# A first stage with the w_mod blocks as stationary operands instead of as moving ones

**Profile.** The page is one execution under the profiler, slowest core; times in us unless marked ns, Lnnn a source line. Parts: engine busy times, 40 slices in busy tenths (PEclk is TensorE's granted clock), DMA queues, the critical chain, the costliest instruction groups (busy, mean ns, idle before and its releaser), DMA issues.

```text
span 2386.2 us, 33542 instructions
## 1 busy us (share of the span) xinstructions
PE 2277.7 (95%) x13860; PEld 1996.9 (84%) x13860; DVE 1686.1 (71%) x2348; ACT 1215.1 (51%) x1591; POOL 278.7 (12%) x328
## 2 busy tenths in 40 slices
PE   7999999899889999999999998989999899999997
PEld 3788888778789999998899998978888688888886
DVE  4786554535778888876666656569888886688887
ACT  2322222343654454455544445557677666577775
POOL 0010100120000110100000002236000112350000
PEclk9999999899999999999999999989999989899999
DMA  7555552222238787776444554238988732489884
GB/s 294 193 186 199 191 192 106 102 80 88 89 143 273 265 329 252 268 272 229 159 159 159 177 201 153 107 132 333 346 317 321 297 107 75 154 339 337 318 317 176
DMA packets 80820, 503.25 MB, mean 211 GB/s; under 512 B 9616, under 2 KB 10720, under 8 KB 28816
## 3 DMA queue, kind: packets, MB, share of 16 engines
q1 hardware_dynamic: 59120, 423.66, 48.1%
q0 software_dynamic: 21536, 77.33, 10.1%
HBM read 499.90 MB, written 1.05 MB: 210 GB/s over the span
## 4 chain that ended last, share of the span: by engine, by line
PE 68%; DVE 18%; ACT 10%; issue 3%; DMA 1%; DVEq 0%; SPq 0%; ACTq 0%
PE bank L440 66%; DVE wl L2129 8%; ACT wh L1437 6%; ACT s L1538 1%; DVE f L2337 1%; DVE s L2328 1%; DVE mring L2168 1%; DMA raw<-in_wmod 1%; PE bank L656 1%; PE bank L1313 1%; DVE rs L2182 0%; DVE hl L2312 0%; ACT H L1547 0%; DVE tmpm L2305 0%; DVE X L2425 0%
## 5 line engine op out<-in xcount | busy, mean ns | idle before, releaser
L2129 DVE TENSOR_TENSOR wl<-raw,wh 128x2048 fp32r<-128x2048 f32 (+1 forms) x437 | 913.0, 2095 | 334.3 <-ACT wh L1437 330.4
L1437 ACT ACTIVATE wh<-raw 128x2048 fp32r<-128x2048 f32 (+1 forms) x437 | 756.8, 1738 | 310.4 <-PE bank L440 308.8
L440 PE MATMUL bank<-hh,wh 128*128 128x258 f32 (+2 forms) x2200 | 691.6, 314 | 32.7 <-DVE wl L2129 9.7
L440 PE MATMUL bank<-hh,wl 128*128 128x258 f32 (+2 forms) x2200 | 674.4, 307 | 0.0
L440 PE MATMUL bank<-hl,wh 128*128 128x258 f32 (+2 forms) x2200 | 673.2, 306 | 0.0
L440 PEld LDWEIGHTS bank<-hh,wh 128*128 128x128 f32 x2200 | 420.8, 191 | 65.9 <-issue 14.0
L440 PEld LDWEIGHTS bank<-hl,wh 128*128 128x128 f32 x2200 | 421.5, 192 | 19.0 <-issue 0.5
L440 PEld LDWEIGHTS bank<-hh,wl 128*128 128x128 f32 x2200 | 420.0, 191 | 19.2
L440 PE MATMUL bank<-wh,hh 128*128 128x512 f32 (+1 forms) x704 | 276.5, 393 | 4.7 <-DVE wl L2129 2.5
L440 PE MATMUL bank<-wl,hh 128*128 128x512 f32 (+1 forms) x704 | 273.4, 388 | 0.0
L440 PE MATMUL bank<-wh,hl 128*128 128x512 f32 (+1 forms) x704 | 273.4, 388 | 0.0
(11 more groups left out here) (497 smaller groups left out, 2696.4 us busy)
## 6 DMA issues: line engine op xcount, KB each, us to landing
raw<-in_wstream SPq DMA_DIRECT2D x393, 1024.0 KB, 4.9
mring<-in_wmodT POOLq DMA_DIRECT2D x128, 512.0 KB, 4.4
raw<-in_wmod SPq DMA_DIRECT2D x6, 1024.0 KB, 8.1
X<-in_xT SPq DMA_DIRECT2D x1, 2048.0 KB, 13.8
mods<-in_wmod SPq DMA_DIRECT2D x2, 1024.0 KB, 20.4
bias<-in_nabias POOLq DMA_DIRECT2D x16, 128.0 KB, 2.6
cB<-in_crow POOLq DMA_DIRECT2D x1, 1024.0 KB, 7.3
c_sglg<-in_sglg POOLq DMA_DIRECT2D x1, 1024.0 KB, 4.9
```

The costliest lines, as they stand in the source:

```text
L440: return e.matmul(out, lhsT, rhs, start=start, stop=stop, skip_group_check=True)
L1437: e.activation(wh[i % NB][:, o], raw[i % NR][:, o], ACT.Copy).then_inc(*slab_high(st.split + m))
L2129: e.tensor_tensor(wl[i % NB][:, o], raw[i % NR][:, o], wh[i % NB][:, o].bitcast(F32), ALU.subtract).then_inc(*slab_low(st.split + m))
```

**Timings so far.**

| | before |
|---|---|
| time, median of 3 runs | 2390.78 us (2390.39 to 2393.13) |
| the profiled execution's own time | 2387.99 us |
| its span | 2386.2 us |
| PE busy | 2277.7 us (95%), 13860 matmul instructions |
| DVE busy | 1686.1 us (71%) |
| ACT busy | 1215.1 us (51%) |
| mean granted TensorE clock | 0.977 of full speed |
| chain of waits, share of the span | PE 68%, DVE 18%, ACT 10%, issue 3%, DMA 1% |
| TensorE idle in the first 100 us, by what ended it | DMA of w_mod 10.3 us, VectorE's `wl` 4.2 us, VectorE's `hl` 3.5 us |

**Reference program.**

```python
silu_c, silu_cx = silu(c), silu(c_ctx)[None]
mod  = (silu_c  @ w_mod[0] + b_mod[0]).reshape(B, 9, 1, 1024)    # w_mod[0] is 1024 x 9216
modx = (silu_cx @ w_mod[0] + b_mod[0]).reshape(1, 9, 1, 1024)
# macaron_half_ffn for x with mod, for ctx with modx; terms 0 and 1 are shift and scale
h = rms_norm(x, g) * (1.0 + scale) + shift
x = x + 0.5 * gate * ((silu(a) * b) @ w_out)      # a, b = split(h @ w_in, 2), 2816 wide each
```

**Patch.** X is loaded ahead of all w_mod blocks. Eight separate buffers hold the eight blocks (four `raw`, a part of `mring`, `cB`, and two of `mods`), so no block waits for another's buffer; slab 0 goes into `raw[0]` once block 0 is read, and blocks 6 and 7 are issued behind it. On TensorE each block is now the stationary operand, in 16 tiles of 128x128, and the two columns of c move; the results are columns already, summed in one bank over the 8 blocks. VectorE's share of the sum, the row copies and the turns are gone. Twelve filler products stand ahead. The token squares come with blocks 0 to 3, the roots with block 4. Slab 0 is split before the norm and slab 1 right after it, ahead of the SiLU of `cB`, whose load now waits for the last block's products. In the norm, VectorE's subtraction for `hl` covers both token sets at once.

```diff
--- before.py
+++ after.py
@@ -181,7 +181,6 @@
 
     early = ExitStack()
     acc0 = sb(early, "acc0", [P, 2, 512])
-    held = sb(early, "held", [2, 3, 512])
     rings = [sb(early, "mring", [P, NM, D])]
     cB = [sb(early, "cB", [P, 2, D])]
     cb_in = signal("s_cb", 16)
@@ -383,7 +382,8 @@
 
 
 
-    first = [r[:] for r in raw] + [ffns[1].mods[:, i, :] for i in range(2)] + [r[:] for r in raw[2:]]
+    first = [r[:] for r in raw] + [t.rearrange("p a b -> p (a b)") for t in (rings[0][:, 0:2, :], cB[0][:])]
+    first += [ffns[1].mods[:, i, :] for i in range(2)]
 
 
     order = []
@@ -573,28 +573,21 @@
             mm(b[:], ones[:], rs[:], True, True).then_inc(*result("roots", nm))
 
         def first_mods():
-            rows = [bank(("row", i), act_out, "held", i) for i in range(3)]
+            b = bank(("first mods",), dve_out, "mv0", 1)
+            st.kept.add(bank_of["first mods",])
+            fill(12)
             for k in range(KC):
                 w.wait_ge(first_in[k], 0)
                 w.wait_ge(act_out, "silu c")
-                for i, b in enumerate(rows):
-                    ins = mm(b[0:2, :], cvec[:, k, :], first[k][:, 512 * i:512 * i + 512], k == 0, k == KC - 1)
+                for m in range(2 * KC):
+                    ins = mm(b[:, 2 * m:2 * m + 2], first[k][:, P * m:P * m + P], cvec[:, k, :], k == 0 and m == 0, k == KC - 1)
                 ins.then_inc(*result("row", k))
-                if k in (2, 3, 4, 5):
-                    for j in (2 * k - 4, 2 * k - 3):
+                if k < 4:
+                    for j in (2 * k, 2 * k + 1):
                         token_square(0, j)
-                if k == 6:
+                if k == 4:
                     token_roots(0, act_out, "rs", 0)
-            b = bank(("first mods",), dve_out, "mv0", 1)
-            for who in range(2):
-                w.wait_ge(dve_out, "macc0", KC - 1, who)
-                for m in range(4):
-                    mm(b[:, 2 * (12 + m) + who:2 * (12 + m) + who + 1], acc0[:, who, P * m:P * m + P], ones[:, 0:1], True, True)
-            w.wait_ge(act_out, "held", 2)
-            w.wait_ge(const_in["ident"], 0)
-            for m in range(12):
-                ins = e.transpose(b[:, 2 * m:2 * m + 2], held[:, m // 4, P * (m % 4):P * (m % 4) + P], ident[0:2, 0:2])
-            ins.then_inc(*result("first mods"))
+            st.kept.remove(bank_of["first mods",])
 
 
         def first_pair(u, l, j, n, nw):
@@ -1502,9 +1495,8 @@
             e.activation(rt[:], rt[:], ACT.Sqrt).then_inc(*act_out("root", 0))
             w.wait_ge(result, "roots", 0)
             e.activation(rs[:], banks[bank_of["roots", 0]][:], ACT.Copy).then_inc(*act_out("rs", 0))
-            w.wait_ge(result, "row", KC - 1)
-            for i in range(3):
-                e.activation(held[:, i, :], banks[bank_of["row", i]][0:2, :], ACT.Copy).then_inc(*act_out("held", i))
+            for j in range(4):
+                split_upto(j + 1)
 
         def norm(nm, terms, tmp, *h_free):
             if h_free:
@@ -1512,8 +1504,6 @@
             for u in range(KC * len(terms)):
                 if nm == 0:
                     k, wi = divmod(u, len(terms))
-                    if u % 4 == 0:
-                        split_upto(u // 4 + 1)
                     w.wait_ge(dve_out, "tmp", nm, u)
                     e.activation(hh[:, k, T * wi:T * wi + T], tmp[:, u % 4, :], ACT.Copy).then_inc(*act_out("hh", nm, u))
                     continue
@@ -2086,6 +2076,7 @@
 
         first_mods()
         norm(0, [(0, 0, 1), (2, 0, 1)], ffns[1].tmp)
+        split_upto(8)
         w.wait_ge(cb_in, 0)
         e.activation(cB[0][:], cB[0][:], ACT.Silu).then_inc(*act_out("silu cb", 0))
         ffn(1, 0)
@@ -2194,25 +2185,14 @@
 
         def first_mods():
             e.memset(ones[:], 1.0).then_inc(*dve_out("ones"))
-            for k in range(KC):
-                w.wait_ge(first_in[k], 0)
-                w.wait_ge(act_out, "silu c")
-                for who in range(2):
-                    acc, c = acc0[:, who, :], cvec[:, k, who:who + 1]
-                    x = first[k][:, 3 * 512:2 * D]
-                    if k == 0:
-                        e.tensor_scalar(acc, x, c, None, ALU.mult).then_inc(*dve_out("macc0", k, who))
-                    else:
-                        w.wait_ge(dve_out, "macc0", k - 1, who)
-                        e.scalar_tensor_tensor(acc, x, c, acc, ALU.mult, ALU.add).then_inc(*dve_out("macc0", k, who))
-                if k == 5:
-                    token_inverse(0)
+            token_inverse(0)
             w.wait_ge(act_out, "rs", 0)
             for k in range(KC):
                 w.wait_ge(x_in, 0)
                 e.tensor_tensor(ffns[1].xr[:, k, :], X[:, k, :], rs[:], ALU.mult).then_inc(*dve_out("xr", k))
-            split_upto(1)
-            w.wait_ge(result, "first mods")
+            for j in range(4):
+                split_upto(j + 1)
+            w.wait_ge(result, "row", KC - 1)
             w.wait_ge(const_in["bmod"], 0)
             b = banks[bank_of["first mods",]]
             for who in range(2):
@@ -2261,23 +2241,21 @@
 
         def first_norm(terms, tmp):
             w.wait_ge(dve_out, "gv", 0, len(terms) - 1)
-            U = KC * len(terms)
-            for u in range(U + 1):
-                if u < U:
-                    k, wi = divmod(u, len(terms))
-                    row, shift, _ = terms[wi]
-                    if u >= 4:
-                        w.wait_ge(dve_out, "hl", 0, u - 4)
+            for k in range(KC + 1):
+                if k < KC:
                     w.wait_ge(dve_out, "xr", k)
-                    e.tensor_scalar(tmp[:, u % 4, :], ffns[1].xr[:, k, T * wi:T * wi + T], GV[:, wi, k:k + 1],
-                                    mvec(row, shift)[:, k:k + 1], ALU.mult, ALU.add).then_inc(*dve_out("tmp", 0, u))
-                if u:
-                    k, wi = divmod(u - 1, len(terms))
-                    c = slice(T * wi, T * wi + T)
-                    w.wait_ge(act_out, "hh", 0, u - 1)
-                    e.tensor_tensor(hl[:, k, c], tmp[:, (u - 1) % 4, :], hh[:, k, c].bitcast(F32), ALU.subtract).then_inc(*dve_out("hl", 0, u - 1))
-                if u % 4 == 0 and u < U:
-                    split_upto(u // 4 + 1)
+                    for wi, (row, shift, _) in enumerate(terms):
+                        u = 2 * k + wi
+                        if k >= 2:
+                            w.wait_ge(dve_out, "hl", 0, u - 4)
+                        e.tensor_scalar(tmp[:, u % 4, :], ffns[1].xr[:, k, T * wi:T * wi + T], GV[:, wi, k:k + 1],
+                                        mvec(row, shift)[:, k:k + 1], ALU.mult, ALU.add).then_inc(*dve_out("tmp", 0, u))
+                if k:
+                    o = 2 * ((k - 1) % 2)
+                    w.wait_ge(act_out, "hh", 0, 2 * k - 1)
+                    e.tensor_tensor(hl[:, k - 1, 0:2 * T], tmp[:, o:o + 2, :].rearrange("p a t -> p (a t)"), hh[:, k - 1, 0:2 * T].bitcast(F32),
+                                    ALU.subtract).then_inc(*dve_out("hl", 0, 2 * k - 2))
+                    dve_out.mark("hl", 0, 2 * k - 1)
 
         def norm(nm, g, terms, n, tmp):
             w.wait_ge(const_in["ng"], 0)
@@ -3293,7 +3271,7 @@
 
         for name in ("ident", "bmod", "ng", "lng", "gateb"):
             load(name)
-        w.wait_ge(first_in[KC - 1], 0)
+        w.wait_ge(result, "row", KC - 1)
         e.dma_start(cB[0][:].rearrange("p a b -> p (a b)"), dram["crow"].partition_broadcast(P)).then_inc(*cb_in(0))
         for n in range(2 * KC, 2 * KC + NM):
             mod(n)
@@ -3407,17 +3385,16 @@
     def sync_program(e):
         w = Lane(e)
         e.dma_start(cvec[:], dram["cvec"]).then_inc(*const_in["cvec"](0))
-        for k in range(KC):
-            if k >= 6:
-                w.wait_ge(result, "row", k - 4)
-                w.wait_ge(dve_out, "macc0", k - 4, 1)
+        e.dma_start(X[:], dram["xT"]).then_inc(*x_in(0))
+        for k in range(6):
             e.dma_start(first[k], dram["wmod"][P * k:P * k + P, :]).then_inc(*first_in[k](0))
-            if k == 1:
-                e.dma_start(X[:], dram["xT"]).then_inc(*x_in(0))
-        for i in range(len(order)):
+        w.wait_ge(result, "row", 0)
+        e.dma_start(raw[0][:], dram["wstream"][0]).then_inc(*raw_in[0]("slab", 0))
+        for k in (6, 7):
+            e.dma_start(first[k], dram["wmod"][P * k:P * k + P, :]).then_inc(*first_in[k](0))
+        for i in range(1, len(order)):
             if i < NR:
-                w.wait_ge(result, "row", i if i < 2 else i + 4)
-                w.wait_ge(dve_out, "macc0", i if i < 2 else i + 4, 1)
+                w.wait_ge(result, "row", i)
             else:
                 w.wait_ge(slab_low, "slab", i - NR)
             e.dma_start(raw[i % NR][:], dram["wstream"][i]).then_inc(*raw_in[i % NR]("slab", i))
```

**Effect.** Run time went up by 1.3%.

| | before | after |
|---|---|---|
| time, median | 2390.59 us (4 runs, 2387.33 to 2393.13) | 2422.59 us (4 runs, 2418.61 to 2425.22) |
| ratio | | 1.0133, 95% interval 1.0114 to 1.0152 |
| the profiled execution, its span | 2387.99, 2386.2 us | 2418.61, 2416.7 us |
| PE busy | 2277.7 us | 2315.4 us |
| mean granted clock | 0.977 | 0.963 |

The kernel became slower by 32 us; the forecast was 17 us slower, and the range ended at 2414. The loss lies in the first 100 us. Part 2 of the page after, 40 slices of 60 us each; the first two digits of the clock's row are those to look at.

The account below looks back on a forecast made before the run. The prediction took TensorE to bound the opening: sums ready at 71 instead of 48, less 6 us given back at the stage's end, (71 - 48) - 6 = +17 us. It forecast 2407 us, range 2394 to 2414.

Parts of the forecast that it names:

- narrow passes at half clock: In the opening stage on TensorE, narrow passes let the clock fall, as in the router, whose granted clock was 0.50.
- the pace of a narrow pass at half clock: Opening stage on TensorE: 0.18 us each, from the router's 24 passes in 4.33 us; 320 passes and the roots take 59 us.
- 2 us of full clock at the start of the stage: At the start of the opening stage the clock is still high, which takes some 2 us off the 59 us.
- block 0 at about 13 us: Loads in the opening: with X ahead, another 1 MB takes 2.7 us after 10.31 us, so block 0 lands at about 13.
- The roots: Opening stage on TensorE: the roots were counted as 1 us in the full-clock sum of blocks, squares and roots.
- 13 + 59 - 2: Opening stage: block 0's landing, passes and roots, less the time at high clock; the sums were forecast ready at about 71.
- the end of the stage gives back 6 us: From MV to slab 1: early splits and the later SiLU remove 4.17 us of idling and 2 us from half clock.
- The prediction's 15: From MV's writing to slab 1, including the half-clock stretch after it: 21 us become 21 - 4 - 2 = 15.
- the full clock kept, 2389 us: Rival for the opening: sums ready at 52, stage nets -2 us, time 2389; a result within 0.2% had chance 0.15.

**Why the prediction was right in its mechanism and wrong in its size.**

**The main cause.** Turned around, a w_mod block is 32 passes of two columns. A stream of these leaves TensorE at 1.2 GHz however busy it is: from 20.0 to 84.6 us it was busy 64.58 of 64.6 us at a granted clock of 0.50. The 320 narrow passes of the stage (256 for the blocks, 64 for the token squares) and the two of the roots took 70.1 us. At the 0.107 to 0.117 us that narrow passes took at the full clock in the kernel before they would be 34 to 38 us (worked out, not run), so the clock makes 32 to 36 us of it. With the old form of the product put back alone, and all else of the change kept, the kernel took 2383.3 us instead of 2422.6. So the product alone turned a gain of 7 us into a loss of 32.

**Right: narrow passes at half clock.** The prediction said that narrow passes let the clock fall, from the router of the kernel before, which ran 16-column passes at 0.50. In the changed kernel they didn't make it fall: it had fallen while TensorE waited for block 0, and they never raised it. That they can lose it was seen when passes of 512 columns were put between them: the full clock came back, four narrow passes took 0.37 us instead of 0.71, and it fell again behind each group of 16 narrow passes in a row. So the price is the clock's, and not a fixed one of the weight load. The Trainium skill, in "TensorE: Matmul & The Clock Gate", section "What's actually happening", says that a monitor sets the clock by how busy TensorE has been. Taken as the busy time of the profile, the traces disagree: it was 100% busy at half clock for 64 us. Here busy time was no sign of the clock; the granted clock has to be read.

**Wrong: the pace of a narrow pass at half clock, forecast as 0.18 us, measured as 0.213.** This is the term that failed. It came from 24 passes in 4.33 us in the router of the kernel before (from 1568.12 on), and that group was not all at half clock. The windows of that stretch, and the group that ran ahead of it at a granted clock of 1.00:

```profile
1568.00:1569.00 1.00, 1.00 (x11) 0.91 0.00 0
1569.00:1570.00 1.00, 1.00 (x6) 0.50 0.00 0
...
1564.38 1.85 PE L440 MATMUL bank<-wg,ones 128*128 128x16 f32 x16
1566.09 1.94 PE L440 MATMUL bank<-wb,ones 128*128 128x16 f32 x16
```

The first 0.7 us of the 24 passes ran at the full clock. With 6 passes of 0.117 us there, 18 are left for 3.63 us, 0.20 us each. The group at 1564.38 gives the price better: 16 passes in 1.71 us at the full clock, 0.107 each, and twice that is 0.214, the pace measured after the change. Over 320 passes the error is 0.033 x 320 = 10.6 us. The Trainium skill, same page, section "LDWEIGHTS (loading the stationary operand)", puts a load at its columns divided by 1.2, in ns; for 128 columns that makes an estimate of 107 ns. The float32 pass here took that at the full clock and twice that, 0.213 us, at half clock.

**Wrong: 2 us of full clock at the start of the stage.** There were none. TensorE idled for 5.49 us ahead of block 0, and the first block was already at 0.214 us a pass.

**Nearly right: block 0 at about 13 us.** It landed at 14.4. This costs 1.4 us. The roots took 1.9 us at half clock and were counted as 1. And the prediction's own terms, 13 + 59 - 2, add up to 70 and not to the 71 it went on with. The four misses, 10.6 + 2 + 1.4 + 0.9 = 14.9 us, account for the way from 70 to 84.6.

**Right: the end of the stage gives back 6 us.** From MV (shift and scale in columns) to slab 1 (the second 1 MB of FFN weights) the kernel took 15.8 us (84.62 to 100.42) where it took 20.9 before. The prediction's 15 for this also held the 2 us of half clock that lay behind slab 1 before; with these, 7.1 us came back. The early splits, the later SiLU and the joint subtraction for `hl` alone, in the kernel before, made it 8.5 us faster (2382.1 us, ratio 0.9970, 0.9960 to 0.9979); what its opening shows is 5.4 of these. That is as much as all of the change without the new product gave (2383.3 us).

**Wrong as a rival: the full clock kept, 2389 us.** The prediction's other way was that narrow passes keep the full clock, as the short token squares did. No stretch of narrow passes alone held it here. The squares before had it with 512-column passes standing between them: the same squares took 1.88 us there and 3.41 here.

Slab 1 starts 31.3 us later than before, and before then lost 2 us to half clock behind it, which makes 29.3 of the 30.5 us between the two spans. The other 1.2 us, and the 1.5 us between this and the medians, are not traced to anything. Nor was it run what X ahead of all blocks cost in the new form: TensorE got its first block 8 us later than before and never waited again, so by estimate up to 8 us of the loss would go with the old order of the loads. With the old form of the product that order made no such difference (MV 0.8 us later than before).

**What to carry to other kernels.**

Before a wide moving operand is turned into a stationary one to save columns, count the passes, and price each at TensorE's half clock if nothing wide stands between them. Here 6 passes of 512 columns (2.74 us), with a quarter of the block left to VectorE, became 32 of two columns (6.85 us), and the narrow work beside them nearly doubled too. And when a pace is read from a group of instructions, look at the granted clock over the same stretch first: a group that spans a change of clock gives a pace that belongs to neither level.

**What the runs showed of the hardware.**

- Work at 1.2 GHz can last: from 14.4 to 84.6 us narrow passes, and two of 512 columns for the roots among them (from 62.26), never raised the clock. Two 256-column passes behind every eight narrow ones didn't either (58 us at 0.50, from 20 to 78), but there the two passes of the roots were followed by 4 us at 2.4 GHz. With two 256-column passes behind every four narrow ones the clock stood at 0.50 up to the roots and at 0.99 for the 21 us behind them: the same mix of work was seen at either level, and in both of these runs the change came right behind the roots. That the roots switch it by themselves isn't so, as the kernel without fillers shows.
- The granted clock reads 1.00 from the start of each profile, but the first passes are slow. In the kernel before (stretch, its length, PE busy, granted clock, DMA share, GB/s), and the filler passes of the kernel after:

```profile
6.40:12.30 5.90, 5.82 (x7) 1.00 0.99 388
12.30:14.80 2.50, 2.39 (x6) 1.00 0.96 400
...
1.06 7.89 PE L440 MATMUL bank<-ones 128*128 128x256 f32 x24 [1.06 <-DVE ones L2187]
```

Both stretches hold the same 512-column passes. Up to 12.3 us they stood about 0.85 us apart, then 0.43, under the same recorded 1.00. By half of the 0.43, an estimate of 0.213 us for 256 columns, the 24 fillers would be 5.1 us; they took 7.89. So a part of the work ran at half clock under a recorded 1.00. In the first microseconds the durations decide, not the record.
